# A fused decoder layer: the output projection in seven half-size products instead of eight

## The edit

The output projection is done by seven products of half-size blocks (512 rows x 1024 x 1024) with fifteen block sums, instead of the eight half-size products of the direct form. The left side gives S1 to S4 (sums of the blocks of y), the right side four sums of the blocks of w_out. In the A units DVE makes the weight sums, 64 subtractions of 128 x 512, one per half step in four of every eight half steps; they are loaded from w_out and stored to DRAM, and the row phase loads them in place of plain weights. The last B unit's half steps do the first product (A11), 12 matmuls each instead of 18, and its result is kept in DRAM. GpSimd makes S3 in that unit with 16 sums and 8 low parts, while ACT makes S3's high parts; DVE makes S2, S1 and S4 in the row phase, between its weight splits. The row phase has 96 tiles of 12 matmuls instead of 104, and the products are combined by DVE with more additions than before (u_sum and z_sum, in the space of the former x rows). The rows of y are loaded two blocks of K at a time.

The diff, cut to its core:

```diff
-OK = 12
-GROUPS = [(h, n) for h in range(2) for n in (1, 2, 3)] + [(0, 0), (1, 0)]
-OUT_TILES = [(g, k) for g, (h, n) in enumerate(GROUPS) for k in range(0 if n else OK, KT)]
+HALF_K = KT // 2
+
+LEFTS = ["S3", "A12", "S2", "S1", "S4", "A22"]
+
+LEFT_AT = {"S3": (0, 512), "A12": (HALF_K, 0), "S2": (HALF_K, 512), "S1": (0, 0), "S4": (HALF_K, 0), "A22": (0, 512)}
+
+T_OF = {"S3": 1, "S2": 2, "S1": 0, "A22": 3}
+
+OUT_OF = {"A12": (0, 0), "S1": (1, 1), "S4": (0, 1), "A22": (1, 0)}
+
+GROUPS = [(x, n) for x in LEFTS for n in range(2)]
+OUT_TILES = [(g, kk) for g in range(len(GROUPS)) for kk in range(HALF_K)]
+STORED = [g for g, (x, n) in enumerate(GROUPS) if x in OUT_OF]
...
+S3_STEPS = {18: "s0 a0", 19: "s1 a1", 20: "l0 s2", 21: "a2 l1", 22: "s3 a3", 23: "l2 s4", 24: "a4 l3", 25: "s5 a5",
+            26: "l4 s6", 27: "a6 l5", 28: "s7 a7", 29: "l6 l7"}
+S3_HIGH = {19: 0, 20: 1, 22: 2, 23: 3, 25: 4, 26: 5, 28: 6, 29: 7}
...
+    scr_part = nc.dram_tensor("first_product_dram", (512, 1024), F32).ap()
+    scr_t = nc.dram_tensor("w_out_sums_dram", (4, 1024, 1024), F32).ap()
...
+            def load_blocks(it, h, blocks):
+
+                wait(sp, sm["t_stored"], it * 128 + 64 * h)
+                c = h * 512
+                for m in blocks:
+                    r0, c0 = ((0, 0), (0, 1024), (1024, 1024), (1024, 0))[m]
+                    sp.dma_start(tbuf[:, m, :], w_out[0, bass.ds(it * P + r0, P), c0 + c:c0 + c + 512])\
+                      .then_inc(sm["t_in"], 16)
+
+            def store_sums(it, h, blocks):
+                sp.wait_ge(sm["t_done"], it * 8 + (4 * h + 4))
+                for m in blocks:
+                    sp.dma_start(scr_t[m, bass.ds(it * P, P), h * 512:(h + 1) * 512], tbuf[:, m, :])\
+                      .then_inc(sm["t_stored"], 16)
...
+                if part_o:
+                    for k in range(2):
+                        w, kk = slice(k * 256 + b * P, k * 256 + (b + 1) * P), 2 * q + k
+                        if d["p"] == 0 and b == 0:
+                            wait(pe, sm["a11_lo"], kk + 1)
+                        mm = three(p_proj[b], w_hi[:, q, w], w_lo[:, q, w], a11(hT_hi, kk), a11(hT_lo, kk),
+                                   kk == 0, kk == HALF_K - 1)
...
+            def out_rows(j, r):
+
+                g, kk = OUT_TILES[j]
+                t = slice(r * P, (r + 1) * P)
+                x = GROUPS[g][0]
+                return three((ps_a, ps_b)[g % 2][:, r, :], operand(hT_hi, x, kk)[:, t], operand(hT_lo, x, kk)[:, t],
+                             w_hi[:, j % 4, :], w_lo[:, j % 4, :], kk == 0, kk == HALF_K - 1)
...
+            def sum_blocks(it, h, m):
+
+                if m == 0:
+                    dve.wait_ge(sm["t_in"], it * 128 + (64 * h + 64))
+                else:
+                    dve.wait_ge(sm["t_done"], it * 8 + (4 * h + m))
+                b11, b12, b22, b21 = (tbuf[:, j, :] for j in range(4))
+                dst, a, b = ((b11, b12, b11), (b12, b22, b12), (b22, b22, b11), (b21, b22, b21))[m]
+                tt(dst, a, b, ALU.subtract).then_inc(sm["t_done"], 1)
...
+            def low_of(x, kk, raw):
+
+                dve.wait_ge(sm[x.lower() + "_hi"], kk + 1)
+                tt(operand(hT_lo, x, kk), raw, operand(hT_hi, x, kk).bitcast(F32), ALU.subtract)\
+                    .then_inc(sm[x.lower() + "_lo"], 1)
...
+            def raw_s2(kk):
+
+                dve.wait_ge(y_in[(HALF_K + kk) // 2], 16)
+                dve.wait_ge(sm["s3_lo"], HALF_K)
+                wait(dve, sm["s2_lo"], kk)
+                wait(dve, sm["s1_raw"], kk)
+                s2 = tbuf[:, 0, :]
+                tt(s2, operand(hT_lo, "S2", kk).bitcast(F32), operand(hT_lo, "S3", kk).bitcast(F32), ALU.subtract)\
+                    .then_inc(sm["s2_part"], 1)
+                dve.wait_ge(sm["s2_part"], kk + 1)
+                tt(s2, s2, operand(hT_hi, "S3", kk).bitcast(F32), ALU.subtract).then_inc(sm["s2_raw"], 1)
...
+            def raw_s1(kk):
+
+                dve.wait_ge(sm["s2_raw"], kk + 1)
+                wait(dve, sm["s1_lo"], kk)
+                s1 = tbuf[:, 1, :]
+                tt(s1, tbuf[:, 0, :], a11(hT_lo, kk).bitcast(F32), ALU.add).then_inc(sm["s1_part"], 1)
+                dve.wait_ge(sm["s1_part"], kk + 1)
+                tt(s1, s1, a11(hT_hi, kk).bitcast(F32), ALU.add).then_inc(sm["s1_raw"], 1)
...
+            def raw_s4(kk):
+
+                dve.wait_ge(sm["a12_lo"], HALF_K)
+                dve.wait_ge(sm["s2_lo"], HALF_K)
+                wait(dve, sm["s4_lo"], kk)
+                hi, lo = tbuf[:, 2, :], tbuf[:, 3, :]
+                tt(hi, operand(hT_hi, "A12", kk).bitcast(F32), operand(hT_hi, "S2", kk).bitcast(F32), ALU.subtract)
+                tt(lo, operand(hT_lo, "A12", kk).bitcast(F32), operand(hT_lo, "S2", kk).bitcast(F32), ALU.subtract)\
+                    .then_inc(sm["s4_part"], 1)
+                dve.wait_ge(sm["s4_part"], kk + 1)
+                tt(hi, hi, lo, ALU.add).then_inc(sm["s4_raw"], 1)
...
+            def sum_group(g):
+
+                x, n = GROUPS[g]
+                last = g == len(GROUPS) - 1
+                if not last:
+                    dve.wait_ge(sm["w_used"], NQ_OUT + HALF_K * (g + 1))
+                if x in OUT_OF:
+                    dve.wait_ge(sm["res_added"], 4 * STORED.index(g) + 4)
+                res = x_buf[n].rearrange("p (r c) -> p r c", r=4)
+                for r in range(4):
+                    ps = (ps_a, ps_b)[g % 2][:, r, :]
+                    if last:
+                        dve.wait_ge(sm["row_summed"], r + 1)
+                    if x == "S2":
+                        tt(u_sum[n][:, r, :], u_sum[n][:, r, :], ps, ALU.add).then_inc(sm["out_ready"], 1)
+                        continue
+                    if x == "S1":
+                        tt(u_sum[n][:, r, :], u_sum[n][:, r, :], ps, ALU.add).then_inc(sm["u_ready"], 1)
+                    tt(res[:, r, :], res[:, r, :], ps, ALU.subtract if x == "A22" else ALU.add)\
+                        .then_inc(sm["out_ready"], 1)
...
+            def out_work(j):
+
+                kk = work_at(j, 10, 1)
+                if kk is not None:
+                    low_of("A12", kk, operand(hT_lo, "A12", kk).bitcast(F32))
+                kk = work_at(j, 7, 4)
+                if kk is not None:
+                    low_of("S2", kk, tbuf[:, 0, :])
+                kk = work_at(j, 4, 4)
+                if kk is not None:
+                    raw_s2(kk)
+                kk = work_at(j, 9, 4)
+                if kk is not None:
+                    low_of("S1", kk, tbuf[:, 1, :])
+                kk = work_at(j, 6, 4)
+                if kk is not None:
+                    raw_s1(kk)
+                kk = work_at(j, 39, 3)
+                if kk is not None:
+                    low_of("S4", kk, tbuf[:, 2, :])
...
+                    if cur and cur["k"] == "A" and 2 <= s % 8 < 6:
+                        sum_blocks(it, s // 8, s % 8 - 2)
...
+            def s3_step(name):
+
+                what, k = name[0], int(name[1])
+                raw = tbuf[:, k % 4, :]
+                if what == "s":
+                    pool.wait_ge(sm["a11_lo"], k + 1)
+                    if k == 0:
+                        pool.wait_ge(sm["t_stored"], 64 * 2 * AH)
+                    wait(pool, sm["s3_lo"], k - 3)
+                    pool.tensor_tensor(raw, a11(hT_hi, k).bitcast(F32), operand(hT_lo, "S3", k).bitcast(F32), ALU.subtract)\
+                        .then_inc(sm["s3_part"], 1)
+                elif what == "a":
+                    pool.wait_ge(sm["s3_part"], k + 1)
+                    pool.tensor_tensor(raw, raw, a11(hT_lo, k).bitcast(F32), ALU.add).then_inc(sm["s3_raw"], 1)
+                else:
+                    pool.wait_ge(sm["s3_hi"], k + 1)
+                    pool.tensor_tensor(operand(hT_lo, "S3", k), raw, operand(hT_hi, "S3", k).bitcast(F32), ALU.subtract)\
+                        .then_inc(sm["s3_lo"], 1)
...
+                    for name in S3_STEPS.get(y_time(first, s), "").split():
+                        s3_step(name)
```

More of the change, by code:

```diff
@@ L286, in decoder_layer @@
         rows = stage_rows[:, 1024:2048].rearrange("p (b c) -> p b c", b=2)
+        u_sum, z_sum = ([x_raw_sb[:, (2 * a + n) * D:(2 * a + n + 1) * D].rearrange("p (r c) -> p r c", r=4)
+                         for n in range(2)] for a in range(2))
         x_slots = x_raw + [expd[:, :, :].rearrange("p a b -> p (a b)"), stage_rows[:, :]]
@@ L304, in decoder_layer @@
             comb_chain comb_done at_hi pv_done o_read o_second o_joined o_squared o_pow o_ready b_sum probs_scaled
-            y_hi y_lo_dve y_lo_pool out_ready row_summed pp_done""".split()
+            out_ready row_summed pp_done
+            t_in t_done t_stored a11_hi a11_lo s3_part s3_raw s3_hi s3_lo a12_hi a12_lo s2_part s2_raw s2_hi s2_lo
+            s1_part s1_raw s1_hi s1_lo s4_part s4_raw s4_hi s4_lo a22_in a22_hi a22_lo p7_copied u_ready z_ready
+            res_added""".split()
```

(167 more changed lines are left out.)

156 lines of the change are left out of this document (63 added, 93 removed).

## The program it belongs to

```python
D_MODEL, SEQ, HEAD_DIM, WINDOW = 2048, 1024, 64, 128      # float32 throughout
def reference(x, ..., w_in, ..., w_out):
    h = rmsnorm(x, norm_w)
    qa, ka, va, ga, qb, kb, vb, gb = jnp.split(h @ w_in, SPLIT_IDX, axis=-1)   # 5376 columns
    # q and k: per-head RMS norm, then rotary
    oa = diff_attention(qa, ka, va, lam)             # mixer A: 8 heads, two causal softmax maps each
    ya = rmsnorm(oa, subln_w) * (1.0 - lam_init) * silu(ga)
    ob = swa_sinks_attention(qb, kb, vb, sinks)      # mixer B: 16 heads, window 128, sinks
    yb = ob * silu(gb)
    y = concatenate([ya, yb], axis=-1)
    return x + y @ w_out
```

## Where the time went without the edit

| what | value |
|---|---|
| median of three runs | 1824.94 us |
| the profiled execution, its own time | 1826.61 us |
| its span | 1824.6 us |
| PE busy | 1791.2 us (98%) |
| DVE busy | 1085.5 us (59%) |
| ACT busy | 799.6 us (44%) |
| POOL (GpSimd) busy | 383.6 us (21%) |
| chain that ended last, PE's share | 94% |
| 200 to 350 us (A units): PE, DVE, ACT, POOL busy of 150 us | 150.00, 96.08, 75.53, 39.87 |
| 1435 to 1445 us (into the last B unit): PE busy of 10 us | 5.88 |
| 1565 to 1575 us (into the row phase): PE busy of 10 us, granted clock | 7.76, 0.66 |

### Its profile

One profiled execution on the slowest core, in us unless ns is written; L12 is line 12 of the kernel. 1 busy time (PEld: TensorE's weight loads), 2 busy tenths in 40 slices (PEclk: granted clock), 3 DMA queues, 4 the chain that ended last, 5 costly groups with the idle time before them and its releaser, 6 DMA issues.

```text
span 1824.6 us, 27778 instructions
## 1 busy us (share of the span) xinstructions
PE 1791.2 (98%) x8920; PEld 1502.8 (82%) x8920; DVE 1085.5 (59%) x2241; ACT 799.6 (44%) x2116; POOL 383.6 (21%) x630
## 2 busy tenths in 40 slices
PE   5999999999999999999999999999999899999999
PEld 4788888888888888888888888888888788788887
DVE  7623565765657656576565766858678775322333
ACT  7312444554445544455444544544444654222221
POOL 2211221412214122141221412314123321000000
PEclk8999999999999999999999999999999999999999
DMA  6222232222222222222222222323323544544445
GB/s 235 60 70 82 74 87 75 74 86 73 86 73 73 85 73 86 73 73 85 73 86 74 74 87 83 100 85 85 107 78 116 200 142 129 177 151 139 144 148 175
DMA packets 254582, 186.00 MB, mean 102 GB/s; under 512 B 29088, under 2 KB 225696, under 8 KB 253344
## 3 DMA queue, kind: packets, MB, share of 16 engines
q1 hardware_dynamic: 254496, 184.90, 33.0%
HBM read 139.75 MB, written 45.09 MB: 101 GB/s over the span
## 4 chain that ended last, share of the span: by engine, by line
PE 94%; DVE 3%; DMA 1%; ACT 1%; issue 0%; SPq 0%; POOL 0%; DVEq 0%; ACTq 0%
PE ps_a L856 23%; PE ps_a L858 23%; PE ps_a L857 23%; PE ps_b L940 3%; PE ps_a L900 3%; PE ps_a L899 3%; PE ps_b L856 3%; PE ps_b L955 3%; PE ps_b L858 3%; PE ps_b L857 3%; PE ps_b L893 2%; PE ps_b L986 1%; DVE hT_lo L1121 1%; PE ps_b L957 1%; PE ps_b L969 1%; PE ps_b L968 1%
## 5 line engine op out<-in xcount | busy, mean ns | idle before, releaser
L856 PE MATMUL ps_a<-hT_hi,w_hi_sb 128*128 128x512 f32 x1696 | 691.6, 408 | 3.2 <-DVE hT_lo L1121 1.4
L858 PE MATMUL ps_a<-hT_hi,w_lo_sb 128*128 128x512 f32 x1696 | 665.0, 392 | 0.0
L857 PE MATMUL ps_a<-hT_lo,w_hi_sb 128*128 128x512 f32 x1696 | 662.0, 390 | 0.0
L858 PEld LDWEIGHTS ps_a<-hT_hi,w_lo_sb 128*128 128x128 f32 x1696 | 318.7, 188 | 70.9
L856 PEld LDWEIGHTS ps_a<-hT_hi,w_hi_sb 128*128 128x128 f32 x1696 | 319.5, 188 | 66.6 <-DVE w_lo_sb L1121 2.3
L857 PEld LDWEIGHTS ps_a<-hT_lo,w_hi_sb 128*128 128x128 f32 x1696 | 320.3, 189 | 57.7
L1121 DVE TENSOR_TENSOR w_lo_sb<-w_raw_sb,w_hi_sb 128x512 fp32r<-128x512 f32 (+1 forms) x320 | 218.4, 685 | 250.9 <-ACT w_hi_sb L658 248.3
L658 ACT ACTIVATE w_hi_sb<-w_raw_sb 128x512 fp32r<-128x512 f32 (+1 forms) x320 | 198.0, 621 | 225.4 <-DMA w_raw_sb<-in_w_out 103.0
L1121 DVE TENSOR_TENSOR ps_a<-ps_a,mask 128x128 f32<-128x128 f32 (+2 forms) x192 | 77.9, 419 | 250.1 <-PE ps_a L900 249.5
L751 ACT ACTIVATE attention_parts<-ps_b 128x512 fp32r<-128x512 f32 (+3 forms) x160 | 76.7, 521 | 216.4 <-PE ps_b L940 216.4
L819 ACT ACTIVATE expd<-ps_a,neg_max 128x256 f32<-128x256 f32 (+7 forms) x128 | 95.0, 742 | 156.4 <-DVE neg_max L1257 153.9
(11 more groups left out here) (128 smaller groups left out, 2594.8 us busy)
## 6 DMA issues: line engine op xcount, KB each, us to landing
w_raw_sb<-in_w_in SPq DMA_DIRECT2D x200, 256.0 KB, 3.0
w_raw_sb<-in_w_out SPq DMA_DIRECT2D x104, 256.0 KB, 3.2
qkv_a_dram<-stage_rows SPq DMA_DIRECT2D x48, 256.0 KB, 2.5
qkv_sb<-qkv_a_dram SPq DMA_DIRECT2D x64, 192.0 KB, 2.8
gates_dram<-stage_rows SPq DMA_DIRECT2D x32, 256.0 KB, 2.7
gate_y<-gates_dram SPq DMA_DIRECT2D x128, 64.0 KB, 2.4
y_dram<-gate_y SPq DMA_DIRECT2D x128, 64.0 KB, 2.3
x_raw_sb<-in_x SPq DMA_DIRECT2D x6, 1024.0 KB, 6.3
```

The costliest lines, as they stand in the source:

```text
L856: pe.matmul(dst, a_hi, b_hi, start=start, stop=False)
L857: pe.matmul(dst, a_hi, b_lo, start=False, stop=False)
L858: return pe.matmul(dst, a_lo, b_hi, start=False, stop=stop)
```

## Measured

Change in run time: -0.83%.

The changed kernel takes 1808.25 us (median of 4 runs, 1808.08 to 1816.30) against 1825.17 us of the kernel before: a ratio of 0.9917, 95% interval 0.9904 to 0.9930. That is 16.9 us of the 43.2 us that 192 matmuls are worth. The profiled execution was the longest of the four (1816.30 us, span 1814.5 us; the other three lie between 1808.08 and 1808.31), so its stage lengths overstate the losses by some 8 us in all.

The account below looks back on a forecast made before the run. TensorE, busy 98% of the span, was taken to bound the kernel. 1824.9 - 21.6 (row phase) - 10 (last B unit) - 3 (gaps) + 1 (weight sums) = 1791 us, 8 times in 10 between 1779 and 1809.

Parts of the forecast that it names:

- 21.6 us from the row phase: Row phase: eight tiles fewer, TensorE holding its pace with weights split up to three tiles ahead; nearly all 21.6 us arrive.
- 10 from the last B unit: Last B unit: of the other 21.6 us only about 10 counted, because the attention loop gets GpSimd's S3 work.
- 3 from two gaps: TensorE's gaps at the start of the last B unit and row phase, waiting for rows of y: about 3 us back.
- less 1 for the weight sums: A units: 44 us more VectorE work, but it is busy 96 of 150 us there; 1 us lost.
- 22 of 21.6 us at worst: Row phase: up to 32 VectorE operations per eight tiles, about 22 us of 21.6 for one stretch, 18 elsewhere.
- steps of 10.5 us: Last B unit: exponentials 2.7, scaling 1.9, S3 sums 2.6, three ACT copies at 0.63, with handovers some 10.5 us.
- The way in which the kernel could have become slower: A units: sums in the chain from scores to maximum to exponential, all 44 us show, 1835 us; slower given 0.05.

## Review

### Why the prediction was right in direction and wrong in size

**The forecast.** It said 1791 us, 34 us faster: 21.6 us from the row phase, 10 from the last B unit, 3 from two gaps, less 1 for the weight sums. Measured was 1808.25 us: inside the range of 1779 to 1809 by less than 1 us, and with half the gain. By estimate from the runs below, some 12 us were missing in the row phase and some 8 in the last B unit, and the gaps gave nearly 3 more than counted.

**The main cause: the row phase came to run at the pace of its weight feed.** The step that failed was "with weights split up to three tiles ahead I expect TensorE to hold its pace, so nearly all 21.6 us should arrive". The kernel before was indeed ahead by all its split buffers, and that was taken to last. In the changed kernel TensorE waited 12.1 us for weight splits from 1560 us on (2.8 us before), and from 1604 to 1790 us the chain that ended last holds no matmul, where before it held nothing else. A weight block passes through one of only two raw buffers: load, ACT copy, VectorE split, then the next load. Per pair of tiles TensorE needs 5.4 us. The load lands in 3.0 us at the median (3.5 for plain blocks of w_out), the copy takes 0.63 and the split 0.69 us; VectorE's other work in the row phase, 130.6 - 48.7 = 81.9 us in 71 tiles, adds 2.3 us to a pair. End to end that is 6.6 us, by estimate, if nothing overlaps; measured were 5.6 us a pair (71 tiles in 200 us), so part of it does overlap. Single loads took up to 8.1 us beside transfers of 1 MB. The prediction added up VectorE's work (22 of 21.6 us at worst) and the buffers ahead, but not the chain through them. With four raw buffers instead of two and nothing else changed, the kernel took 1798.11 us, 10.1 us less, and the row phase, from its ninth tile to the end, was 19.7 us shorter than before the change. The same loop gave way when its other links were shortened: 1800.65 us with VectorE's sums over 16 columns, 1799.30 us with transfers of 1 MB cut to a quarter. So VectorE's work alone and slow loads alone are each half an answer; two buffers made them add up.

**The last B unit: 10 us counted, about 2 arrived, and another loop holds it.** The forecast took steps of 10.5 us, from a loop of exponentials, GpSimd's scaling and sums, and ACT copies, where TensorE alone would need 9.1. The seven steps from the unit's first exponential to its eighth took 82.3 us with four raw buffers, 11.8 us each, against 83.9 us before the change. What failed here is the sum for the loop: it set VectorE's own work at nothing (and four exponentials with their reads at 2.7 us, which take 1.9, since each read overlaps the next exponential). In one step of 11.83 us that the trace shows whole, 7.6 us are VectorE's program order (join, gate, q parts, weight split, row copy, mask, maximum) between ACT's copies and the next exponential, and GpSimd and TensorE are not in it; over the seven steps of the changed kernel about a fifth of the chain is TensorE's. Narrowing the two weight splits of each step to 16 columns, on top of the four buffers, took the kernel to 1790.75 us and the seven steps from 82.3 to 78.6 us, with TensorE's work unchanged. Narrowing GpSimd's S3 sums there instead gave 1795.73 us, 2.4 us less, with runs that overlap those of the four buffers alone; VectorE operations got shorter. What remains between the steps at 10.4 us and more and TensorE's 9.1 us was not taken apart further.

**The gaps: better than forecast, and the first for another reason.** The forecast had both wait for rows of y, and smaller pieces of y give back 3 us in all. The first exponential of the last B unit comes at 1436.3 us with four buffers, against 1442.0 us before: 5.7 us from the first gap alone. But between 1425 and 1445 us of the kernel before no engine's wait ends with a load. What stood ahead of that exponential was VectorE's low parts of y, and two operations on four columns while GpSimd made its own low parts; the second ended at 1441.75 us, GpSimd at 1441.72 (from the timelines of both engines):

```profile
1432.55 4.62 DVE L1121 TENSOR_TENSOR hT_lo<-hT_lo,hT_hi 128x1024 fp32r<-128x1024 f32 x4
...
1436.74 4.98 POOL L1507 TENSOR_TENSOR hT_lo<-hT_lo,hT_hi 128x1024 fp32r<-128x1024 f32 x2 [4.89 <-ACT hT_hi L787]
1438.61 0.84 DVE L1121 TENSOR_TENSOR neg_max<-neg_max,sink_t 128x4 f32<-128x4 f32 x1
1439.48 2.27 DVE L1277 TENSOR_SCALAR neg_max<-neg_max 128x4 f32<-128x4 f32 x1
```

With four buffers VectorE has two low parts of 512 columns there instead, 1.29 us, and the two small operations take 0.16 and 0.17 us. The three differences add up to 6.1 us, about the 5.7 that were gained; no run took them one by one. The second gap, at the start of the row phase, did not close: between 1560 and 1580 us TensorE is busy 17.41 of 20 us at a granted clock of 0.91 with four buffers (17.22 and 0.83 before). There ACT waits 5.5 us for a weight load beside loads of 1 MB, where before the last rows of y were late. After eight tiles of the row phase the kernel with four buffers is 1552.9 - 1544.9 = 8.0 us ahead of the one before, 5.7 of it from the first gap and 2.3 from the last B unit; with the 19.7 us of the row phase that makes its 27.7 us.

**The weight sums in the A units: free, as forecast.** 44 us of VectorE work were added there. The last exponentials of the third B unit start at 1425.0 us in the changed kernel and at 1425.1 us in the one before. The way in which the kernel could have become slower, with these sums in the chain from scores to exponential, did not come about.

### What to carry to other kernels

When a change takes work from the engine that bounds a stage and gives other work to the engine that feeds it, sum the feeding chain through one buffer (load, conversion, what the feeding engine does in between) and divide by the number of buffers, as well as each engine's busy time: VectorE was busy only 65% of the row phase, and its work still helped to hold it. Two loads in flight more were worth 10 us here, at least as much as either shortening of the work in the loop (7.6 and 9.0 us). And a step that looks bound by its busiest engine may be held at the same length by a loop of other engines: before a gain is counted on, sum the next loop in program order.

### What the runs showed of the hardware

A VectorE operation on four columns, the maximum with the sinks, took 1.10 us while GpSimd made its sums (it ended at 1498.42 us, GpSimd's sum at 1498.40) and 0.16 us with these narrowed to 16 columns; over the last B unit the mean of its kind was 342 ns against 162 ns. The reduction just ahead of it, which reads PSUM, took 1.22 and 1.23 us. The Trainium skill's page "SBUF — State Buffer", section "Who interferes with whom", says that a VectorE instruction with two inputs in SBUF contends with a GpSimd instruction that reads SBUF, and that one with at most one such input, outside the modes that use both ports, does not; these rows agree with it, as far as they go. In the kernel before, an operation on four columns with one input in SBUF took 2.27 us beside GpSimd's low parts, where it took 0.17 us without them; no run shows in which mode it ran.

Loads of 256 KB landed in 3.1 us at the median from 1600 to 1800 us, and took up to 7.3 us beside transfers of 1 MB, at a mean DMA share of only 0.50; just before that stretch one took 8.1 us.
